# Attention stage: u tiles by three products, out tiles before and after the attention, shift summed in PSUM, query groups scored two at a time

### What is the reference?

```python
mod = silu(c) @ w_ada + b_ada
sh1, sc1, g1, sh2, sc2, g2 = split(mod, 6)
h = rmsnorm(x, norm1_g) * (1 + sc1) + sh1
q, k, v, u = split(h @ w_in, 4)                      # 512 columns each
attn = dilated_attention(q, k, v)                    # 8 heads of 64, causal, dilated
pool = multiscale_pool(u, pool_w, pool_scale)        # trailing means of u, minus u, times pool_w
x = x + g1 * (concat([attn, pool]) @ w_out)
h2 = rmsnorm(x, norm2_g) * (1 + sc2) + sh2
# 8 heads: queries h2 @ w_q, scores against 2 x 128 sub-keys, top 16 of each half,
# top 16 of the 256 sums, then y = sum of gate * gelu(u_e . h2) * v_e over those experts
x = x + g2 * peer_ffn(h2, w_q, sub_keys, expert_u, expert_v)
return rmsnorm(x, final_g)
```

### What was edited?

The u tiles become split tiles. Half of `hT`, which only the whole u tiles read beyond the own tokens, is not made. Three of the four pool out tiles are issued ahead of the attention, in place of eight `keep_busy` products, and the attention goes by key block. The last v tile goes by block too. The addition of `shift_row` moves from VectorE to TensorE, and the two transposes become products with the identity. Query groups are turned and scored after groups 1 and 3; groups 2 and 3 are copied by ScalarE.

```diff
-WHOLE = [*(PLACE["ada", n] for n in range(N_ADA)), *range(STREAM["kq"] + HC, STREAM["value2"]), *range(STREAM["out2"], N_TILES)]
+WHOLE = [*(PLACE["ada", n] for n in range(N_ADA)), *range(STREAM["kq"] + HC, STREAM["pool_in"]), *range(STREAM["out2"], N_TILES)]
...
# TensorE
-        def tokens_tile(j, k, first_bank, blocks):
-            for n in range(2):
-                c = 2 * k + n
-                nc.tensor.wait_ge(*rest_at(j, n))
-                for b, count in enumerate(blocks):
...
+        def tokens_tile(j, k, first_bank, blocks, by_block=False):
+            def products(n, b):
+                c, tokens = 2 * k + n, slice(b * P, b * P + blocks[b])
+                return add_parts(banks[first_bank + b][0:blocks[b], :], (h_hi[:, c, tokens], h_lo[:, c, tokens]),
+                                 (w_hi[:, turn(j) % 2, half(n)], w_lo[:, turn(j) % 2, half(n)]), c == 0, c == DC - 1)
+
+            for m in range(2):
+                if m == 0 or not by_block:
+                    nc.tensor.wait_ge(*rest_at(j, m))
+                for l in range(2 if by_block else len(blocks)):
+                    if by_block and l and m == 0:
+                        nc.tensor.wait_ge(*rest_at(j, 1))
+                    step = products(l, m) if by_block else products(m, l)
                 step.then_inc(tile_used, 1)
...
-        whole_tokens(base, 0, 2, P)
+        tokens_tile(base, 0, 2, (P,))
         sum_ada(N_MOD - 1)
...
-        whole_tokens(base + 1, 1, 2, P)
+        tokens_tile(base + 1, 1, 2, (P,))
         nc.tensor.wait_ge(attention_copied, HC + 2)
         scores()
         for k in range(2, 4):
-            whole_tokens(base + k, k, 2, P)
+            tokens_tile(base + k, k, 2, (P,))
...
-        tokens_tile(base + 3, 3, 6, KEPT_BLOCK)
-        nc.tensor.wait_ge(x_rows_ready, 1)
-        nc.tensor.wait_ge(probs_copied_by_vector, 1)
-        keep_busy(5, 8)
-        nc.tensor.wait_ge(attention_copied, HC + 6)
-        attend()
+        tokens_tile(base + 3, 3, 6, KEPT_BLOCK, by_block=True)
...
+        for n in range(3):
+            out2_tile(n)
+        nc.tensor.wait_ge(x_rows_ready, 1)
+        nc.tensor.wait_ge(probs_copied_by_vector, 1)
+        for k in range(2):
+            nc.tensor.wait_ge(attention_copied, HC + 5 + k)
+            step = attend(k)
+        step.then_inc(attended, 1)
+        for n in range(3, len(OUT2_TILES)):
+            out2_tile(n)
         keep_busy(7, 7)
         row_norm(0)
         keep_busy(7, 7)
+        nc.tensor.wait_ge(gain_ready, 3)
+        for j in range(DC // QUARTERS):
+            mm(banks[0][:, chunk(j)], shift_row[:, chunk(j)], ident, start=j == 0, stop=False)
         nc.tensor.wait_ge(x_rows_ready, 2)
         for j in range(DC // QUARTERS):
-            step = nc.tensor.transpose(banks[0][:, chunk(j)], x_rows[:, chunk(j)], ident)
+            step = mm(banks[0][:, chunk(j)], x_rows[:, chunk(j)], ident, start=False, stop=j == DC // QUARTERS - 1)
...
         for g in range(4):
             for k in range(4):
                 own_rows(base + 4 * g + k, k, banks[4 + g], h2T, P)
-                if g and k == 0:
+                if g in (1, 3) and k == 0:
                     turn_queries(g - 1)
-                if g in (1, 2) and k == 1:
+                if g in (1, 3) and k == 1:
                     score_keys(g - 1)
-                if g == 2 and k == 1:
-                    for c in range(DC):
...
+            if g == 1:
+                turn_tokens(0, HC)
+                turn_queries(1)
+                turn_tokens(HC, DC).then_inc(rows_turned, 1)
+                score_keys(1)
-        score_keys(2)
         turn_queries(3)
         score_keys(3)
# ScalarE
         for n in range(DC):
-            if 0 < n < HC - 1:
-                round_tile(base + n + 1)
+            if 0 < n < HC + 1:
+                round_tile(split_at("kq", n + 1))
...
         nc.scalar.copy(qk[:, HC:DC, OWN_COLS], ...)
+        round_tile(base + 2)
+        copy_mods("pool_in", 0)
         load_table(ACT.Exp)
-        round_tile(base + 4)
-        copy_mods("pool_in", 0)
+        round_tile(base + 3)
         nc.scalar.wait_ge(att_peak, 1)
         for i in range(PARITIES):
             act(probs[:, i, :], probs[:, i, :], ACT.Exp, ...)
+        round_tile(base + 4)
         nc.scalar.wait_ge(tile_used, used_at(base + 3))
         nc.scalar.copy(up_rows[:, :], banks[2][:, :]).then_inc(attention_copied, 1)
...
-        nc.scalar.wait_ge(tile_used, used_at(base - 1))
         for k in range(2):
+            nc.scalar.wait_ge(tile_used, used_at(base - 1, k))
             nc.scalar.copy(v2_sb[rows_of, k, :], banks[6 + k][rows_of, :]).then_inc(attention_copied, 1)
...
         for g in range(4):
+            if g == 3:
+                copy_queries(2)
             nc.scalar.wait_ge(tile_used, used_at(base + 4 * g + 3))
             nc.scalar.copy(pq_rows[:, g, :], banks[4 + g][:, 0:P]).then_inc(pq_copied, 1)
+            if g == 3:
+                copy_queries(3)
-            if g == 2:
+            if g == 1:
                 nc.scalar.wait_ge(rows_turned, 4)
# VectorE
-        tt(hT[:, :, :], scratch2[:, :, 0:P], ...)
+        tt(hT[:, :, :], scratch2[:, :, OWN_COLS], ...)
...
-            if 0 < n < HC - 1:
-                rest_tile(base + n + 1)
+        for n in range(1, HC + 1):
+            rest_tile(split_at("kq", n + 1))
...
         add_mod_row(gain1_row, 0, row_consts[:, 0, :]).then_inc(gain_ready, 1)
+        rest_tile(base + 2)
+        rest_tile(base + 3)
         for i in range(PARITIES):
             nc.vector.wait_ge(att_scored, i + 1)
             stt(probs[:, i, :], banks[4 + i][:, KEPT_COLS], A_DIM ** -0.5, bias[:, i, :], ...)
...
-        stt(x_rows[:, :], gain1_row[:, :], row_root[:, 0:1], scale_row[:, :], ALU.mult, ALU.mult).then_inc(vector_chain, 1)
-        nc.vector.wait_ge(vector_chain, chain())
-        tt(x_rows[:, :], x_rows[:, :], shift_row[:, :], ALU.add).then_inc(x_rows_ready, 1)
+        stt(x_rows[:, :], gain1_row[:, :], row_root[:, 0:1], scale_row[:, :], ALU.mult, ALU.mult).then_inc(x_rows_ready, 1)
...
         find_experts(0)
         lower_best(0)
-        copy_queries(2)
...
-        copy_queries(3)
         find_experts(1)
```

More of the change, by code:

```diff
@@ L297, in build @@
             pT = sb("pT", [2, PARITIES, P], attention)
-            hT = sb("hT", [DC, P], attention)
+            hT = sb("hT", [DC, OWN], attention)
+            sb("hT_end", [DC * (P - OWN)], attention)
         experts = [sb(f"experts{b}", [2, D], rest) for b in range(3)]
@@ L944, in tensor_program @@
             product3(banks[n % 2][:, KEPT_COLS], base + n, kept_parts)
-        def tokens_tile(j, k, first_bank, blocks):
-            for n in range(2):
-                c = 2 * k + n
-                nc.tensor.wait_ge(*rest_at(j, n))
-                for b, count in enumerate(blocks):
-                    tokens = slice(b * P, b * P + count)
-                    step = add_parts(banks[first_bank + b][0:count, :], (h_hi[:, c, tokens], h_lo[:, c, tokens]),
-                                     (w_hi[:, turn(j) % 2, half(n)], w_lo[:, turn(j) % 2, half(n)]), c == 0, c == DC - 1)
+        def tokens_tile(j, k, first_bank, blocks, by_block=False):
[10 more added lines that the diff above has]
+                    step = products(l, m) if by_block else products(m, l)
                 step.then_inc(tile_used, 1)
@@ L979, in transpose_probs, with attend @@
                 step.then_inc(probs_turned, 1)
-        def attend():
+        def attend(k):
+            keys_of = slice(0, KEPT_BLOCK[k])
             for i in range(PARITIES):
                 for pair in range(PAIRS):
-                    h = 2 * pair + i
-                    for k in range(2):
-                        keys_of = slice(0, KEPT_BLOCK[k])
+                        h = 2 * pair + i
                         step = mm(banks[1][A_DIM * i:A_DIM * (i + 1), pair * OWN:(pair + 1) * OWN],
                                   v2_sb[keys_of, k, h * A_DIM:(h + 1) * A_DIM], pT[keys_of, k, i, pair * OWN:(pair + 1) * OWN],
-                                  start=k == 0, stop=k == 1)
-            step.then_inc(attended, 1)
+                                  start=k == 0 and pair == 0, stop=k == 1 and pair == PAIRS - 1)
+            return step
         def turn_x():
@@ L1010, in own_rows @@
             step.then_inc(tile_used, 2)
[L1013 to L1018, removed]
         nc.tensor.wait_ge(x_copied, DC + 3)
@@ L1048, in tensor_program, with out2_tile @@
         turn_x()
-        tokens_tile(base + 3, 3, 6, KEPT_BLOCK)
-        nc.tensor.wait_ge(x_rows_ready, 1)
-        nc.tensor.wait_ge(probs_copied_by_vector, 1)
-        keep_busy(5, 8)
-        nc.tensor.wait_ge(attention_copied, HC + 6)
-        attend()
+        tokens_tile(base + 3, 3, 6, KEPT_BLOCK, by_block=True)
         base = STREAM["out2"]
-        for n, (part, k) in enumerate(OUT2_TILES):
+        def out2_tile(n):
+            part, k = OUT2_TILES[n]
```

(37 more changed lines are left out.)

### What did one profiled run look like?

The page is one execution under the profiler, slowest core; times in us unless marked ns, Lnnn a source line. Parts: engine busy times, 40 slices in busy tenths (PEclk is TensorE's granted clock), DMA queues, the critical chain, the costliest instruction groups (busy, mean ns, idle before and its releaser), DMA issues.

```text
span 584.4 us, 9049 instructions; the slowest of 8 cores (576.8 to 584.4 us)
## 1 busy us (share of the span) xinstructions
PE 523.9 (90%) x3401; PEld 396.9 (68%) x3401; DVE 395.6 (68%) x743; ACT 287.6 (49%) x672; POOL 102.3 (18%) x115
## 2 busy tenths in 40 slices
PE   4999999999997999999999999999999777776764
PEld 4776667566766988999999899988678652221221
DVE  3888887577896657997897887878251586434333
ACT  4748343382464548999996454445452122111112
POOL 1000000210320211443340010012200052233300
PEclk9999999999998999999999999999999966555555
DMA  8969755367220597999999899993883569999993
GB/s 234 276 219 299 227 169 171 119 191 230 85 73 0 150 320 232 306 308 306 273 298 317 282 319 301 302 322 128 228 288 92 200 192 324 330 336 335 336 331 125
DMA packets 33627, 139.87 MB, mean 239 GB/s; under 512 B 3877, under 2 KB 4144, under 8 KB 29296
## 3 DMA queue, kind: packets, MB, share of 16 engines
q1 hardware_dynamic: 27648, 100.68, 54.9%
q0 software_dynamic: 5648, 38.26, 20.2%
q10 hardware_dynamic: 288, 0.36, 0.3%
HBM read 139.15 MB, written 0.13 MB: 238 GB/s over the span
## 4 chain that ended last, share of the span: by engine, by line
PE 64%; DMA 16%; DVE 13%; ACT 4%; issue 3%; SPq 0%; ACTq 0%; DVEq 0%
PE psum L555 17%; DMA experts<-in_experts,expert_i 14%; PE psum L554 8%; PE psum L511 6%; PE psum L513 6%; PE psum L512 6%; PE psum L656 3%; DMA ring<-in_tiles 2%; PE psum L636 2%; DVE w_lo L1541 2%; PE psum L826 1%; PE psum L1125 1%; PE psum L621 1%; PE psum L1017 1%; PE psum L1008 1%
## 5 line engine op out<-in xcount | busy, mean ns | idle before, releaser
L555 PE MATMUL psum<-ff,w_hi 128*128 128x448 f32 x256 | 81.0, 374 | 0.2 <-DVE w_lo L1541 0.2
L555 PE MATMUL psum<-h,w_hi 128*128 128x448 f32 x256 | 79.9, 375 | 0.0
L511 PE MATMUL psum<-h,w_hi 128*128 128x256 f32 (+1 forms) x256 | 77.0, 301 | 1.1 <-DVE w_lo L1541 0.8
L1541 DVE TENSOR_TENSOR w_lo<-ring,w_hi 128x512 fp32r<-128x512 f32 x98 | 65.9, 713 | 16.9 <-ACT w_hi L1156 16.5
L2048 DVE CUSTOM_DVE_ANT_0 experts<-experts,psum 128x1024 f32<-128x1024 f32 x32 | 39.0, 1221 | 54.8 <-DMA experts<-in_experts,expert_i 52.0
L512 PE MATMUL psum<-h,w_hi 128*128 128x256 f32 (+1 forms) x256 | 72.0, 281 | 0.0
L513 PE MATMUL psum<-h,w_lo 128*128 128x256 f32 (+1 forms) x256 | 71.9, 281 | 0.0
L554 PE MATMUL psum<-ff,w_lo 128*128 128x224 f32 x248 | 66.6, 268 | 0.2 <-DVE w_lo L1541 0.2
L1156 ACT CAST w_hi<-ring 128x512 fp32r<-128x512 f32 x100 | 57.7, 618 | 14.6 <-PE psum L513 8.6
L554 PE MATMUL psum<-h,w_lo 128*128 128x224 f32 x224 | 60.2, 269 | 0.1
L1541 DVE TENSOR_TENSOR w_lo<-ahead,w_hi 128x512 fp32r<-128x512 f32 x72 | 48.1, 705 | 16.1 <-ACT w_hi L1156 14.7
(11 more groups left out here) (368 smaller groups left out, 996.5 us busy)
## 6 DMA issues: line engine op xcount, KB each, us to landing
ring<-in_tiles SPq DMA_DIRECT2D x71, 512.0 KB, 7.1
ahead<-in_tiles SPq DMA_DIRECT2D x68, 512.0 KB, 7.3
more_ring<-in_tiles SPq DMA_DIRECT2D x49, 512.0 KB, 7.0
const<-in_const POOLq DMA_DIRECT2D x1, 1504.0 KB, 9.4
mixT<-in_x SPq DMA_DIRECT2D x2, 512.0 KB, 8.8
const<-in_const POOLq DMA_DIRECT2D x2, 512.0 KB, 7.9
xT<-in_x_kept SPq DMA_DIRECT2D x1, 896.0 KB, 8.2
ks<-in_filt_w POOLq DMA_DIRECT2D x1, 512.0 KB, 7.0
```

The lines of the kernel that those rows point to most:

```text
L511: mm(out, weight[0], moving[0], start=start, stop=False, skip_group_check=skip)
L555: step = mm(banks[bank][:, 0:2 * KEPT], w[0], both, start=begin, stop=last and c == DC - 1)
L1541: tt(w_lo[:, turn(j) % 2, half(n)], tile_of(j)[:, half(n)], w_hi[:, turn(j) % 2, half(n)], ALU.subtract).then_inc(rest_by_vector, 1)
```

### What were the times without the change?

| | before |
|---|---|
| time, median of 3 runs | 582.36 us (581.58 to 582.61) |
| the profiled execution, its time | 585.7 us |
| its span (core 3, the slowest) | 584.4 us |
| TensorE busy, share of the span | 523.9 us, 90% |
| VectorE, ScalarE busy | 68%, 49% |
| chain that ended last | PE 64%, DMA 16%, DVE 13% |
| mean granted TensorE clock, 8 cores | 0.905 to 0.908 |
| on the chain: u tiles begin, end | 416.99 us, 425.62 us |
| on the chain: last v product ends, out tiles end | 439.71 us, 447.82 us |
| on the chain: peer queries begin | 452.46 us |
| on the chain: first expert search begins | 460.21 us |
| on the chain: first gather starts | 469.84 us |
| one product 128x512 of a split v tile, on the chain | 0.23 us |

### What happened to the run time?

Slower: a run takes 0.86% more time than it did.

The changed kernel took 587.61 us, the kernel before on the same chip 582.40 us: ratio 1.0086, 95% interval 1.0072 to 1.0100. It is slower by 5.2 us. One of its four runs took 644.25 us, at a lower granted clock on four cores, and does not count in the ratio.

What follows compares the result with a forecast made beforehand. TensorE was taken to bound the attention stage up to the second query group's key scores, then DMA. Terms summed to about +0.5 us without the clock; with a likely half clock it predicted 584.6 us, range 581.5 to 587.3.

Steps and rivals of the forecast that it cites:

- the direction: Whole kernel: slower by over 0.2% at chance 0.6, within 0.2% at 0.23, faster by over 0.2% at 0.17.
- the clock: Value tiles after TensorE's 3.5 us without work: at half clock they lose two to three us more, likelier than not.
- the time ahead of the u tiles: Attention stage before the u tiles: the prediction names no cost there.
- the early scoring of the second query group: Second group scored ahead of the third: saves about 1.7 us, including a 1.07 us gap.
- The hole ahead of the v tiles: Between last u rest and first value product: serial work of about 4.3 us, value tiles start 3.3 us later.
- Three out tiles ahead of the attention, in place of filler: Before the attention: out tiles replace 1.78 us of idle filler, counted as given back.
- The shift by products instead of a VectorE addition: At the row turn: dropping VectorE's add saves nothing, four full products replace two transposes, about +0.7 us.
- the matmul time that three products save: Four u tiles: six products take 1.4 us against 1.88 us a whole tile, so about 1.9 us of matmul goes.

### Why the prediction had the direction but too small a size

The main cause of the 5.2 us is the order of VectorE's and ScalarE's work around the scores. A tile that goes by three products is rounded by ScalarE, and VectorE makes the rest, that is the tile less its rounded part. VectorE makes the rests of the last two u tiles ahead of the score bias, and ScalarE rounds the first v tile only after the exponentials of the scores, so TensorE waits 2.8 us for that tile's rest and then runs it at half clock. With only this order changed and the u tiles still by three products, the first expert search of VectorE, which starts the gathers, came 4.6 us earlier, counted from the second block's first norm (the norm, below), and the kernel took 584.17 us, 0.27% under the kernel before in the same series, where the changed kernel is 0.9% over it. This cause, the direction and the clock were foreseen. Two steps of the sum failed: the time ahead of the u tiles, which it put at nothing and which took 1.1 us, and the early scoring of the second query group, which it put at 1.7 us saved and which gave 1.0.

- *The hole ahead of the v tiles.* The prediction added up the work between the last u rest and the first v product (score bias, maximum, negation, exponentials, rounding, rest) to 4.3 us, and expected 3.5 us without work for TensorE and v tiles 3.3 us late. The links were right: they took 3.9 us, TensorE waited 2.8 us, and this piece of the stage lost 2.7 us.
- *The clock.* The prediction held a half clock likelier than not, at two to three microseconds, and its time had room for 1.7. Twelve filler products in the hole, with nothing else changed, gave back 1.6 us: the v products then took 0.23 instead of 0.43 us. The kind was right; the cost lies a little under the two to three. The reason given for it does not hold: the hole was said to be as long as an idle stretch of the kernel before, but TensorE's wait in that stretch is 5.33 us long. That the clock also falls behind a wait of 2.8 us was measured only with this change: in the changed kernel on all eight cores of one execution and on four of another.
- *The k tiles: the step that was missing.* The prediction charged nothing ahead of the u tiles, and gave no reason. In fact the shorter `hT` let GpSimd's four casts start 0.2 us earlier against VectorE's work, in the middle of a rest; that rest took 3.18 instead of 0.69 us, and TensorE stood still for 0.9 us ahead of the third k tile. Holding the casts until after the v tiles brought the rests to 1.29 us a tile and the search 1.1 us forward. With the order around the scores changed as well, moving the casts brought the search forward by the same 1.1 us, but the kernel's time showed no further gain (0.22% under the kernel before, 0.27% with the order alone). That it is the shorter `hT` that moves the casts is read from what released GpSimd in the two traces; with the long `hT` and whole u tiles put back together, the casts began as late as before and the rests took their old times, but `hT` alone was not put back. The GPSIMD Engine Reference of the Trainium skill, § 1 Specifications, says that GpSimd shares its SBUF interfaces with VectorE and contends with its instructions that have two SBUF inputs. The rest is such an instruction, and the trace agrees where it took 3.18 us for 0.69; but in the kernel before the casts began 0.58 us into one, and it took its 0.69 us.
- *Three out tiles ahead of the attention, in place of filler.* Predicted 1.78 us back, the length of the filler; measured 1.7. That the two are so close is in part luck: the out tiles took 0.5 us more than before (5.06 against 4.55 us) and the attention products 0.4 us less (1.36 against 1.77 us), which the prediction did not mention.
- *The shift by products instead of a VectorE addition.* Predicted 0.7 us added behind a filler that had become the bound, measured 0.6.
- *Scoring the second query group early: the mis-sized term.* Predicted 1.7 us back, measured 1.0, and that only where TensorE had paused 1.07 us ahead of the third group. On two cores of the kernel before without that pause the search began 60.6 us behind the norm, and 7.2 us behind the copy of the turned rows that the peer queries read; the changed kernel needs 7.4 us. So the new order by itself saves nothing, and the 0.6 us that the prediction counted beyond the pause, without saying from what, did not come. In their place the products that turn the token rows now stand ahead of the scores: sixteen records of them took 0.88 us on the path, 0.055 us each, where thirty records of the query products took 0.87 us, 0.029 us each.

Together the prediction's terms made +2.2 us; the measured ones (k tiles, hole, v tiles with the half clock, out tiles, shift, scoring) make 1.1 + 2.7 + 1.8 - 1.7 + 0.6 - 1.0 = +3.5 at the first search on the profiled cores, and +4.7 against the cores without the pause. The remainder up to the measured 5.2 us stays open. The traces do not show how often that pause occurs in the timed runs of the kernel before, whose profiled execution was itself 3.3 us longer than their median. Nor do they show a loss behind the first search: there the profiled core took 124.2 us before and 121.9 us after, and the cores of one execution differ by 1.5 to 3.5 us.

One thing was right for a reason worth keeping: the matmul time that three products save (1.9 us predicted) does not reach the end. With the order changed and the casts moved, the search came 59.6 us behind the norm; with whole u tiles it came at 59.7 us. With the order changed and the casts moved, TensorE still waits 0.9 us for the fourth u tile's rest, behind the activation table load.

### What carries over to other kernels?

When work is added to the queues of two engines so that a third has less to do, write down the new order of those two and find the first item the next stage needs: here it stood behind work that it did not depend on, and two moved lines gave back 4.6 us. Look for what a shortened instruction released; here an engine that started 0.2 us sooner landed in the middle of another's work, and that work took 2.5 us longer. Where a wait leaves TensorE empty, close it, or fill it: the 2.8 us wait brought another 1.6 us of half clock with it, and unread products in it gave back those 1.6 us but not the wait.

### What did the runs show of the hardware?

- VectorE's two-input rest, 128 x 512, took 3.18 instead of 0.69 us when GpSimd's casts began 0.36 us into it, and 0.69 us when they began 0.58 us into it. The first was so on all eight cores in the changed kernel, the second on all eight in the kernel before. A GpSimd memset of 128 x 1024 that ran beside the rest before it left it at 0.69 us.
- A hole of nearly the same length cost the clock on some cores and not on others of one execution of the changed kernel: 2.81 us on a core whose next stretch showed 0.52, 2.79 us on one that stayed at 1.00. The difference at the first search was 1.6 us.
- The level of one kernel differs between series of runs: the kernel before took 582.4 us beside the result and 585.3 to 586.1 us in the experiments. The stage differs less: on the cores whose clock fell, the first search of the changed kernel began 65.1 to 65.3 us behind the norm in both.
